# Log-gate sums on VectorE, and thirteen tiles transposed by VectorE in place of TensorE, in a two-layer hybrid trunk

### What does this kernel compute?

```python
D_MODEL, SEQ, DEPTH = 2048, 256, 2          # x: (1, 256, 2048) float32; D_FF = 5632
for i in range(DEPTH):
    h = rms_norm(x, norm_mix[i])
    x = x + (gla_mixer if i == 0 else fox_mixer)(h, ...)   # both end in (...) @ w_o
    h = rms_norm(x, norm_ffn[i])
    x = x + (silu(h @ w_gate) * (h @ w_up)) @ w_down

# gla_mixer, 4 heads of 256 key and 512 value columns
q, k, v, r, g_lr = split(h @ w_in)          # 1024, 1024, 2048, 2048, 16 columns
log_a = log_sigmoid(g_lr @ w_g2 + b_g2) / 16
q = heads(q) * 256 ** -0.5
b = cumsum(log_a, over the rows)            # o = causal (q.k weighted by exp(b_t - b_s)) @ v
return (rms_norm(o) * silu(r)) @ w_o
```

### Which lines change?

1. The four query and key tiles are no longer turned by TensorE. VectorE transposes them from `stage` in 32x32 blocks, sixteen instructions a tile after the chunks 5 to 8, right into `gla_qT` and `gla_kT`; the factor on the queries goes into a scaled copy of the row factors (`qrstd`), and the copies from `tp` are gone.
2. Of the residual tiles, the first three of each output projection and of the first layer's down projection (nine in all) are transposed by VectorE into `ht_raw`, four instructions after each of the chunks 4 to 7; the high and low halves are read from there after the eighth chunk instead of from `tp` after the seventh. The fourth of each stays with TensorE. TensorE's loop over the output tiles is unrolled.
3. The three sums of the log gate leave GpSimd: VectorE makes (u - 1) - exp(-|z|) in the instruction that made u - 1 and adds it to the minimum, and the running sum subtracts the logarithm as it goes.

The diff, with only the lines that matter:

```diff
@@ -105,7 +105,7 @@
     g = 0
-    for name, tiles in (("gla_qk", 2 * QT), ("gla_y", GH), ("gla_o", DT), ("ffn0", FT),
+    for name, tiles in (("gla_y", GH), ("gla_o", DT), ("ffn0", FT),
                         ("down0", DT), ("fox_qk", 2 * DT), ("fox_y", DT), ("fox_o", DT), ("ffn1", FT)):
...
@@ -147,6 +147,7 @@
         ohr = sb("o_rstd", [P, GH, TB])
+        qrstd = sb("gla_q_rstd", [P, TB])
...
@@ -370,9 +372,8 @@
-                with pe.Fori(0, DT // 2) as i:
-                    for t in range(2):
-                        tile(t, Lin(c_o, 2 * CH, i), t * CH, yt_hi, yt_lo, turn_n=Lin(g_o - 1 + t, 2, i))
+                for t in range(DT):
+                    tile(t % 2, Lin(c_o), t * CH, yt_hi, yt_lo, turn_n=Lin(g_o - 1) if t == 0 else None)
...
@@ -385,7 +386,6 @@
                     tile(t % 2, Lin(c_down), t * HCH, ht_hi, ht_lo, HCH,
-                         turn_n=Lin(g_down - 1 + t) if t and g_down is not None else None,
                          ready=g_up + FT if t == 0 else None, rows_first=g_down is None and t == DT - 1)
...
@@ -446,8 +446,7 @@
                 if m == 0:
-                    pe.wait_ge(tp_hi, G["gla_y"])
-                    pe.wait_ge(tp_lo, G["gla_y"])
+                    pe.wait_ge(qk_turned, 2 * QT)
                     pe.wait_ge(z_abs, 2)
...
@@ -490,8 +489,7 @@
             for t in range(2 * QT + 2 * DT):
-                tile(t % 2, Lin(C["gla_in"]), t * CH, xt_hi, xt_lo,
-                     turn_n=Lin(t - 1) if 1 <= t <= 2 * QT else None, mid=jobs.get((t, 1)),
+                tile(t % 2, Lin(C["gla_in"]), t * CH, xt_hi, xt_lo, mid=jobs.get((t, 1)),
                      before=first_turns if t == 0 else None)
...
@@ -620,11 +620,11 @@
-            def turn_x(n, gain, t):
+            def turn_x(n, gain, t, src=tp):
                 ac.wait_ge(turned, n + 1)
                 for kk in range(4):
                     k = 4 * t + kk
-                    last = nc.scalar.activation(xt_hi[:, k, :], tp[:, kk, :], ACT.Copy,
+                    last = nc.scalar.activation(xt_hi[:, k, :], src[:, kk, :], ACT.Copy,
                                                 scale=gcol[:, gain + k:gain + k + 1])
...
@@ -669,7 +669,8 @@
                     tile(Lin(c_o), t * CH, first if t == 0 else lambda: squares(g_o + t - 1, norm, t - 1),
-                         first_turn if t == 0 else lambda: turn_x(g_o + t - 1, gain, t - 1))
+                         first_turn if t == 0 else None,
+                         swapped_tile=(lambda: turn_x(g_o + t - 1, gain, t - 1, hraw)) if t else None)
...
@@ -695,8 +696,9 @@
                     else:
-                        tile(Lin(c_down), t * HCH, lambda: squares(g_down + t - 1, after, t - 1),
-                             lambda: turn_x(g_down + t - 1, (GAIN_MIX0, 0, GAIN_MIX1, 0)[after], t - 1), chunks=HCH)
+                        tile(Lin(c_down), t * HCH, lambda: squares(g_down + t - 1, after, t - 1), chunks=HCH,
+                             swapped_tile=lambda: turn_x(g_down + t - 1, (GAIN_MIX0, 0, GAIN_MIX1, 0)[after], t - 1,
+                                                         hraw))
...
@@ -745,18 +747,16 @@
             c0 = Lin(C["gla_in"])
-            g0 = G["gla_qk"]
-            def gla_qk_turn(n):
-                t = n - g0
-                dst, s, f = (qT, (KD // GH) ** -0.5, 4 * t) if t < QT else (kT, 1.0, 4 * (t - QT))
-                ac.wait_ge(turned, n + 1)
-                nc.scalar.activation(dst[:, f:f + 2, :], tp[:, 0:2, :], ACT.Copy, scale=s).then_inc(tp_hi, 1)
             def stage_qk(t):
-                scaled(lambda b: stage[:, b, :], t % 2, c0 + (t + 1) * CH, 0, ACT.Copy, staged,
-                       free=Lin(g0 + t))
+                ac.wait_ge(chunk_used, C["gla_in"] + (t + 1) * CH)
+                if t:
+                    ac.wait_ge(qk_turned, t)
+                for b in range(TB):
+                    scale = qrstd[:, b:b + 1] if t < QT else rstd[:, 0, b:b + 1]
+                    last = nc.scalar.activation(stage[:, b, :], acc[:, t % 2, b, :], ACT.Copy, scale=scale)
+                last.then_inc(qk_staged, 1)
...
@@ -772,7 +772,7 @@
             def gate_ln():
-                ac.wait_ge(u_done, 2)
+                ac.wait_ge(u_done, 1)
                 nc.scalar.activation(dec[:, :, :], uu[:, :, :], ACT.Ln).then_inc(l_done, 1)
...
@@ -843,8 +843,8 @@
                         ac.wait_ge(rstd_ready, 1)
-                    tile(c0, t * CH, lambda: empty(t - 1),
-                         (lambda: gla_qk_turn(g0 + t - 1)) if t <= 2 * QT else None, jobs.get((t, 1)))
+                        link(nc.scalar.activation(qrstd[:, :], rstd[:, 0, :], ACT.Copy, scale=(KD // GH) ** -0.5))
+                    tile(c0, t * CH, lambda: empty(t - 1), None, jobs.get((t, 1)))
             out_and_ffn(C["gla_o"], G["gla_o"], C["ffn0"], G["ffn0"], C["down0"], G["down0"], 1,
...
@@ -981,13 +984,13 @@
-            def turn_x(n, gain, t):
+            def turn_x(n, gain, t, src=tp):
                 ve.wait_ge(tp_hi, n + 1)
                 for kk in range(4):
                     k = 4 * t + kk
                     last = nc.vector.scalar_tensor_tensor(
-                        out=xt_lo[:, k, :], in0=tp[:, kk, :], scalar=gcol[:, gain + k:gain + k + 1],
+                        out=xt_lo[:, k, :], in0=src[:, kk, :], scalar=gcol[:, gain + k:gain + k + 1],
                         in1=xt_hi[:, k, :].bitcast(F32), op0=ALU.mult, op1=ALU.subtract)
...
@@ -1039,9 +1042,13 @@
                     add_x(g_o + t, m + t if t else None, t % 2, c_o + (t + 1) * CH, t, saved + t)
-                for t in range(DT):
-                    tile(Lin(c_o), t * CH, first if t == 0 else lambda: add_o(t - 1),
-                         first_turn if t == 0 else lambda: turn_x(g_o + t - 1, gain, t - 1))
+                def four_swaps(n):
+                    return lambda j: swap_h(n, 4 * (j - 3), 4) if 3 <= j < 7 else None
+                tile(Lin(c_o), 0, first, first_turn)
+                for t in range(1, DT):
+                    tile(Lin(c_o), t * CH, lambda: add_o(t - 1), swaps=four_swaps(Lin(g_o + t - 1)),
+                         swapped_tile=lambda: turn_x(g_o + t - 1, gain, t - 1, hraw))
...
@@ -1088,7 +1092,8 @@
                                            c_down + t * HCH, t - 1, saved + DT + t - 1),
-                             lambda: turn_x(g_down + t - 1, GAIN_MIX1, t - 1), chunks=HCH)
+                             chunks=HCH, swaps=four_swaps(Lin(g_down + t - 1)),
+                             swapped_tile=lambda: turn_x(g_down + t - 1, GAIN_MIX1, t - 1, hraw))
...
@@ -1109,12 +1113,21 @@
-            def gla_qk_turn(n):
-                t = n - g0
-                dst, s, f = (qT, (KD // GH) ** -0.5, 4 * t) if t < QT else (kT, 1.0, 4 * (t - QT))
-                ve.wait_ge(turned, n + 1)
-                nc.vector.tensor_scalar(dst[:, f + 2:f + 4, :], tp[:, 2:4, :], s, None, ALU.mult).then_inc(tp_lo, 1)
+            def swap_qk(t, first, count):
+                if first == 0:
+                    ve.wait_ge(qk_staged, t + 1)
+                f = 4 * (t % QT)
+                src = stage[:, :, :].rearrange("p b (k c) -> p b k c", c=P)
+                dst = (qT if t < QT else kT)[:, f:f + 4, :].rearrange("p k (b t) -> p b k t", t=P)
+                for i, j in QUADS[first:first + count]:
+                    last = nc.vector.transpose(dst[32 * j:32 * j + 32, :, :, 32 * i:32 * i + 32],
+                                               src[32 * i:32 * i + 32, :, :, 32 * j:32 * j + 32])
+                if first + count == len(QUADS):
+                    last.then_inc(qk_turned, 1)
+            def qk_swaps(t):
+                return lambda j: swap_qk(t, 4 * (j - 4), 4) if j >= 4 else None
...
@@ -1143,17 +1156,24 @@
                 ve.wait_ge(u_done, 1)
-                nc.vector.tensor_scalar(bT[:, :, :], uu[:, :, :], 1.0, None, ALU.subtract).then_inc(u_done, 1)
+                nc.vector.scalar_tensor_tensor(out=bT[:, :, :], in0=uu[:, :, :], scalar=1.0, in1=absz[:, :, :],
+                                               op0=ALU.subtract, op1=ALU.subtract).then_inc(u_done, 1)
+            def gate_rest():
+                ve.wait_ge(u_done, 2)
+                ve.wait_ge(z_min, 2)
+                nc.vector.tensor_tensor(minz[:, :, :], minz[:, :, :], bT[:, :, :], ALU.add).then_inc(la_done, 1)
             def running_sums():
                 ve.wait_ge(la_done, 1)
-                ve.wait_ge(consts_made, 1)
+                ve.wait_ge(l_done, 1)
                 for f in range(GF):
                     for b in range(TB):
                         s = slice(b * P, (b + 1) * P)
-                        last = nc.vector.tensor_tensor_scan(bT[:, f, s], ones[:, 0:P], minz[:, f, s], 0.0,
-                                                            ALU.mult, ALU.add)
+                        last = nc.vector.tensor_tensor_scan(bT[:, f, s], minz[:, f, s], dec[:, f, s], 0.0,
```

(25 more changed lines are left out.)

### What does the profiler show before the change?

One profiled execution on the slowest core, in us unless ns is written; L12 is line 12 of the kernel. 1 busy time (PEld: TensorE's weight loads), 2 busy tenths in 40 slices (PEclk: granted clock), 3 DMA queues, 4 the chain that ended last, 5 costly groups with the idle time before them and its releaser, 6 DMA issues.

```text
span 2361.8 us, 30199 instructions
## 1 busy us (share of the span) xinstructions
PE 2348.7 (99%) x10734; PEld 1949.8 (83%) x10734; DVE 1409.7 (60%) x1563; ACT 1071.7 (45%) x1243; POOL 157.6 (7%) x187
## 2 busy tenths in 40 slices
PE   9899999999999999999999999999999999999999
PEld 7788878888888888888888888888888888888887
DVE  4658655566666666444465555555667666665443
ACT  5444454444444444444444456445444444444333
POOL 2223210000000000000011110001000000000000
PEclk9999999999999999999999999999999999999999
DMA  6455456666666666655667665655666666666664
GB/s 212 133 168 160 143 155 195 186 195 194 190 193 190 197 191 193 191 191 189 180 183 192 177 209 150 168 178 187 187 195 195 189 193 195 190 192 200 204 199 145
DMA packets 229428, 435.58 MB, mean 184 GB/s; under 512 B 17524, under 2 KB 19672, under 8 KB 229224
## 3 DMA queue, kind: packets, MB, share of 16 engines
q1 hardware_dynamic: 224416, 430.49, 60.9%
q0 software_dynamic: 608, 3.69, 0.4%
q10 hardware_dynamic: 4328, 0.37, 0.1%
HBM read 432.38 MB, written 2.11 MB: 184 GB/s over the span
## 4 chain that ended last, share of the span: by engine, by line
PE 98%; DVE 1%; ACT 0%; issue 0%; POOL 0%; POOLq 0%; DVEq 0%; ACTq 0%
PE acc L343 31%; PE acc L345 31%; PE acc L344 31%; PE wk L467 1%; PE tp L310 1%; DVE w_lo L948 1%; PE wk L519 0%; PE tp L529 0%; ACT act L619 0%; PE wk L441 0%; PE tp L401 0%; PE wk L545 0%; PE wk L546 0%; PE wk L547 0%; PE wk L518 0%; PE wk L477 0%
## 5 line engine op out<-in xcount | busy, mean ns | idle before, releaser
L948 DVE TENSOR_TENSOR w_lo<-raw,w_hi 128x1024 fp32r<-128x1024 f32 x816 | 1030.4, 1273 | 755.9 <-ACT w_hi L583 755.3
L583 ACT ACTIVATE w_hi<-raw 128x1024 fp32r<-128x1024 f32 x816 | 861.4, 1060 | 1037.2 <-PE acc L345 991.7
L343 PE MATMUL acc<-w_hi,xt_hi 128*128 128x512 f32 x2304 | 904.7, 393 | 7.9 <-DVE w_lo L948 4.6
L345 PE MATMUL acc<-w_hi,xt_lo 128*128 128x512 f32 x2304 | 898.0, 390 | 0.0
L344 PE MATMUL acc<-w_lo,xt_hi 128*128 128x512 f32 x2304 | 897.6, 390 | 0.0
L343 PEld LDWEIGHTS acc<-w_hi,xt_hi 128*128 128x128 f32 x2304 | 433.2, 188 | 100.9 <-issue 7.3
L345 PEld LDWEIGHTS acc<-w_hi,xt_lo 128*128 128x128 f32 x2304 | 433.1, 188 | 90.8
L344 PEld LDWEIGHTS acc<-w_lo,xt_hi 128*128 128x128 f32 x2304 | 433.3, 188 | 89.7 <-issue 1.0
L343 PE MATMUL acc<-w_hi,ht_hi 128*128 128x512 f32 x704 | 274.2, 389 | 0.0
L345 PE MATMUL acc<-w_hi,ht_lo 128*128 128x512 f32 x704 | 273.9, 389 | 0.0
L344 PE MATMUL acc<-w_lo,ht_hi 128*128 128x512 f32 x704 | 273.9, 389 | 0.0
(11 more groups left out here) (180 smaller groups left out, 914.7 us busy)
## 6 DMA issues: line engine op xcount, KB each, us to landing
raw<-in_ffn_w_gate_dram SPq DMA_DIRECT2D x176, 512.0 KB, 4.5
raw<-in_ffn_w_up_dram SPq DMA_DIRECT2D x176, 512.0 KB, 4.3
raw<-in_ffn_w_down_dram SPq DMA_DIRECT2D x176, 512.0 KB, 4.6
raw<-in_fox_w_in_dram SPq DMA_DIRECT2D x128, 512.0 KB, 5.1
raw<-in_gla_w_in_dram SPq DMA_DIRECT2D x96, 512.0 KB, 4.0
raw<-in_gla_w_o_dram SPq DMA_DIRECT2D x32, 512.0 KB, 4.6
raw<-in_fox_w_o_dram SPq DMA_DIRECT2D x32, 512.0 KB, 4.0
xres<-in_x_dram SPq DMA_DIRECT2D x8, 256.0 KB, 6.9
```

The source lines that it names most:

```text
L343: pe.matmul(o, xh, wh, start=(k == 0), stop=False)
L345: last = pe.matmul(o, xl, wh, start=False, stop=(k == chunks * KC_CHUNK - 1))
L583: nc.scalar.activation(w_hi[:, slot, :], raw[:, slot, :], ACT.Copy).then_inc(hi_done, 1)
L948: nc.vector.tensor_tensor(w_lo[:, slot, :], raw[:, slot, :], w_hi[:, slot, :].bitcast(F32), ALU.subtract).then_inc(lo_done, 1)
```

### What were the times without the change?

| | before |
|---|---|
| median of 3 runs | 2360.78 us (2360.7 to 2363.42) |
| the profiled execution, its span | 2363.62 us, 2361.8 us |
| TensorE busy | 2348.7 us (99%) |
| VectorE busy | 1409.7 us (60%) |
| ScalarE busy | 1071.7 us (45%) |
| GpSimd busy | 157.6 us (7%) |
| mean granted TensorE clock | 0.999 |
| addition to the residual, one (VectorE L981) | 1225 ns |
| square of one row block (ScalarE L619) and its sum's read | 624 ns and 186 ns |
| high half, low half of a turned residual column block (L627, L989) | 476 ns, 477 ns |

### Did it help?

Faster: a run takes 0.66% less time than it did.

The changed kernel takes 2345.91 us (median of 4 runs, 2345.72 to 2348.33) beside 2361.45 us of the kernel before: a ratio of 0.9934, 95% interval 0.992 to 0.9948, about 15.5 us less. The profiled execution took 2346.09 us, its span 2344.3 us; that of before had been 2363.62 us, some 2 us above its kernel's median, so differences between the two traces are somewhat larger than those between the times.

A forecast was written before the change was run, and what follows sets the result against it. TensorE, busy 99% of the span, was taken to bound the kernel. From 2360.8 us, less 12.6 for the tiles, plus 4 for output-stage waits, less 3.5 at the log gate, came 2348.7; predicted 2349 us, range 2342 to 2356.

The forecast's parts named there:

- TensorE sets the end: Whole kernel: TensorE is busy 99% of the span; VectorE and ScalarE only hand it split weight chunks in time.
- Thirteen tiles at 0.97 us, 12.6 us, all on the path: Nine residual, four query and key tiles: eight transposes each leave TensorE, 0.97 us a tile, shortening the run by 12.6 us.
- 4 us lost again in the two output stages: Output projections: VectorE uses up the three-chunk lead in the third tile; TensorE waits 1.5 to 2.5 us in each.
- A tile was reckoned at 23.1 us of VectorE: Output tiles: VectorE's differences, addition, blocks, halves and waiting for ScalarE total 23.1 us, against a tile of 21.8 us.
- The log gate, 3.5 us gained: Log gate: of about 9 us lost there before, 5.5 us stay lost, so 3.5 us are gained.
- 5.5 us still lost at the log gate: Log gate: VectorE gets about 3.7 us of gate arithmetic and 7.0 us of blocks in one tile; 5.5 us stay lost.
- The bad case, 2366 us: All three stages: VectorE falls behind, the clock drops, some 9 us lost in each; slower by over 0.2%, chance 0.05.

### Why was the prediction right, and where its terms were off?

The kernel was forecast at 2349 us and measured at 2345.9, the kernel before at 2361.45. The direction and the bound (TensorE sets the end) were right, and so was the price of a tile on TensorE; the gain of 12.1 us became 15.5. Nearly half of it came from the log gate, to which the forecast gave 3.5 us. That the sum came within 3 us is partly luck: two terms too pessimistic by 3.4 and 1 us stand against a loss of 1.6 that was not foreseen.

- **Main cause of the outcome.** Two things left TensorE's path, and experiments priced both. Moving only the log gate's three sums from GpSimd to VectorE took the kernel from 2360.6 to 2353.7 us, 7.0 us. The thirteen tiles, which no longer cost TensorE eight transposes each, brought the rest: the four query and key tiles 1.4 us more (2352.2), the nine residual tiles about 6.3 (2345.9). These are 14.7 us of the 15.5; the other 0.8 is what the kernel before differs by between the two series (2360.64 and 2361.45).
- **Thirteen tiles at 0.97 us, 12.6 us, all on the path: right in price, not wholly kept.** TensorE's transposes fell from 33.1 to 19.7 us busy. By the traces the nine residual tiles brought 8.6 us in the three stages where they lie (8.0 by a second trace of the changed kernel), near the forecast's 8.7; 1.2 to 1.6 of them were lost again further on, in the attention.
- **4 us lost again in the two output stages, because VectorE would fall behind: mis-sized, it was 0.6.** TensorE's starts there moved by 2.4 and 2.8 us of 2.9 each. A tile was reckoned at 23.1 us of VectorE and took 22.4. About half of that is a mean: eight differences were taken at 1.273 us each, a mean over the whole run that includes the stretched ones; undisturbed they take 1.23. The rest is mostly the wait for ScalarE's squares, 2.4 us for 2.7. With 0.7 us of drift a tile in place of 1.3, the lead of three chunks holds over three tiles.
- **The log gate, 3.5 us gained: too low, and its cause seen only in half.** "The differences slowed beside GpSimd" and "a wait for the key tile's copy" were put side by side as causes. They are one: while GpSimd did three 128x2048 sums of 5.5 us, three of VectorE's differences took 5.6 us each in place of 1.2, and TensorE ran out of chunks; the copy stood in the same queue. With the copy and the transposes kept and only the sums moved to VectorE, the 3.1 us wait was gone. By adding three such GpSimd operations on an unused buffer to the changed kernel, 7.2 us were lost again. This is what the Trainium skill, "SBUF — State Buffer", section "SBUF: two separate sides", describes as an exclusive lock held for the whole instruction; the traces agree, and in them block transposes, with one SBUF input, run on undisturbed at 0.44 us. Which engine waits varies: at 146 us in the changed kernel four differences kept their 1.2 us and GpSimd's operation took 6.2 us, where one of its size takes 2.8.
- **5.5 us still lost at the log gate, as VectorE gets its sums and the blocks in one tile: too high.** VectorE's 5.8 us of gate work there (3.3 more than before; the forecast took 3.7) and 7.0 us of blocks did make TensorE wait, and the four query and key tiles brought 1.4 us instead of 3.9; but that is 2.5 us. With VectorE's second gate sum put a tile later TensorE's waits there vanished and its work came 1.8 us sooner (in the time, 2344.3 against 2345.1 us, that is not told from scatter); the other 0.7 us is not accounted for.
- **Not foreseen: about 1.6 us in the second layer's attention.** No instruction changed there, but the logits took 92.6 us instead of 91.0, with a wait of TensorE for a low half of about that length. In the same traces a chunk of weights landed late beside a broadcast of 2.1 MB; that this is the cause is argued, not tested. It was so in all five traces of kernels with the residual tiles on VectorE (0.9 to 1.7 us) and in none of the other three. What shifts the transfers against each other stays open.
- **The bad case, 2366 us, by VectorE falling behind in three stages with the clock dropping: did not come.** The granted clock stayed at 1.00 at the log gate and on average. Nor is a dip needed for a loss of that size: with three GpSimd operations added to the changed kernel as a bare load TensorE came 6.8 us late at a clock of 1.00.

The misses add up as 3.4 us from the output stages and 1 us from the gate and key tiles together (8.4 timed for 7.4 forecast), less the 1.6 us of the attention: 2.8 of the 3.4 us by which the gain was put too low. The kernel before accounts for most of the rest: it took 2361.45 us beside the changed kernel, and the forecast started from 2360.78.

### What carries over to other kernels?

Before pricing an engine's slack by the mean of a group, look at its longest instances: a few differences of 5.6 us among 816 of 1.2 move the mean by little more than 1% (1273 to 1256 ns) and cost the kernel 7 us. A GpSimd operation with its data in SBUF is not free work off the critical path when VectorE feeds that path with two-input instructions and the lead is short: three differences of 5.6 us in a row stopped TensorE, while fourteen of 2.9 to 3.4 us, spread over 90 us of the same layer, did not. Short VectorE instructions that replace it can be worth more than what they cost. A wait named after one instruction may belong to whatever its engine was doing before it.

### What did the runs show of the hardware?

- A VectorE subtraction with both inputs in SBUF, 1.2 us alone, took up to 5.63 us beside GpSimd's 128x2048 operations of 5.5 us, and ended 1.0 to 1.1 us after the operation that it met; 32x32 block transposes on VectorE kept their 0.436 us beside GpSimd, four of them 1.77 to 1.78 us.
- The reverse happens too: a 128x1024 GpSimd subtraction took 6.19 us beside four such VectorE subtractions in a row, which kept their 1.2 us; others of its size took 2.81 us and stretched a VectorE subtraction to 2.9 us.
- GpSimd's subtraction of one 128x2048 buffer from itself into itself took 4.5 us (three in 13.53), its sums of two different buffers 5.4 to 5.5 us, each with about 1.0 us of it beside a VectorE subtraction that was still running.
- VectorE makes a 128x2048 addition in 2.3 us and a scalar form of two inputs in 2.29 us, where GpSimd took 5.4 to 5.5 us beside VectorE's differences.
- TensorE's granted clock was 0.58 from 115 to 120 us in the kernel before and 0.74 in the 5 us behind, the lower of its two levels (1.2 GHz) for part of each, after 15 us of which it was busy 10.3; in the kernel with the bare GpSimd load it stayed at 1.00 though TensorE was busy only 13.2 of 20 us.
